# Splitting the second attention's outputs pair by pair, with the sample's queries copied by ScalarE

### Which function is being tuned?

```
h = rms_norm(x); a_q,a_k,a_v, b_q,b_k,b_v, i_q,i_k,i_w = split(h @ w_in)
o_a = stick_breaking(a_q, a_k, a_v)                        # 8 heads of 64
o_b = top-k sparse softmax attention(b_q, b_k, b_v, idx)   # 8 heads of 64
x = x + concat(o_a, o_b) @ w_out
x = x + conv_ffn(rms_norm(x))
```

### What was edited?

The split of tiles 4, 5 and 6 (second attention, pairs 0 to 2) moves into b_phase, behind steps 5, 9 and 13, each right behind the evacuation of its pair, on the 512 prompt columns only. Tile 7 follows ahead of the sample's product with the values. A new step "OS" splits the 32 sample columns of the four tiles with two copies and two subtractions. The high parts of tiles 4 to 7 now lie over memory of the first attention's sample keys and values. The copies of the sample's queries into q_smp move from VectorE's step "W" to ScalarE, as new steps "QS" behind steps 0, 1, 4 and 8.

```diff
 def b_phase():
+    for p in range(PAIRS - 1):
+        after[QB * p + 5] += [("O", PAIRS + p)]
+    for p, j in enumerate((0, 1, 4, 8)):
+        after[j] += [("QS", p)]
     for j in range(9):
         after[j] += [("TOPK", 1)]
...
-    s += [("BV", "s")]
+    s += [("O", KT - 1), ("BV", "s"), ("OS",)]
 def layer_steps(l):
-    s += [("O", j) for j in range(KT // 2, KT)]
...
+            o_high_k = same.enter_context(nc.sbuf_tensor("o_high_k", [P, 2, TOK], F32R))
         ks_t = {"a": ..., "b": ...}
+            o_high_a = same.enter_context(nc.sbuf_tensor("o_high_a", [P, 2, TOK], F32R))
         vs_nat = {"a": ..., "b": ...}
...
         def o_high(j):
-            return act_lo[:, (j + KT // 2) % KT, :]
+            if j < PAIRS:
+                return act_lo[:, j + PAIRS, :]
+            return (o_high_a, o_high_k)[(j - PAIRS) // 2][:, j % 2, :]
+        def o_cols(j):
+            return slice(0, TOK if j < PAIRS else SEQ)
# ScalarE
                 elif k == "O":
-                    act.wait_ge(o_out.sem, o_out.at(l, ("a" if j < PAIRS else "b", "s")))
+                    act.wait_ge(o_out.sem, o_out.at(l, ("a", "s") if j < PAIRS else ("b", j - PAIRS)))
-                    act.activation(o_high(j), o_t[:, j, :], ACT.Copy).then_inc(o_hi.sem, 1)
+                    act.activation(o_high(j)[:, o_cols(j)], o_t[:, j, o_cols(j)], ACT.Copy).then_inc(o_hi.sem, 1)
+                elif k == "QS":
+                    act.wait_ge(r_done.sem, r_done.at(l, ("bq", pair)))
+                    act.wait_ge(o_full.sem, o_full.at(l, ("a", "s")))
+                    for e in range(2):
+                        r = slice(e * HD, (e + 1) * HD)
+                        act.activation(q_smp[r, pair, e, :], q_t[r, q_slot("bq", pair), SEQ:TOK], ACT.Copy)
+                elif k == "OS":
+                    act.wait_ge(o_out.sem, o_out.at(l, ("b", "s")))
+                    act.wait_ge(v_out.sem, v_out.at(l, "b"))
+                    act.activation(o_high_a[:, :, SEQ:TOK], o_t[:, PAIRS:PAIRS + 2, SEQ:TOK], ACT.Copy)
+                    act.activation(o_high_k[:, :, SEQ:TOK], o_t[:, PAIRS + 2:KT, SEQ:TOK], ACT.Copy).then_inc(o_hi.sem, 1)
# TensorE, "wo"
-                                pe.wait_ge(o_split.sem, o_split.at(l, j))
+                                pe.wait_ge(o_split.sem, o_split.at(l, j if j < PAIRS else "s"))
# VectorE, "W" of bq
-                        for pair in (range(2) if p == 1 else [p] if p else []):
-                            for e in range(2):
-                                r = slice(e * HD, (e + 1) * HD)
-                                dve.tensor_copy(q_smp[r, pair, e, :], q_t[r, q_slot("bq", pair), SEQ:TOK])
...
                 elif k == "O":
-                    dve.tensor_tensor(act_hi[:, j, :], o_t[:, j, :], o_high(j).bitcast(F32), ALU.subtract).then_inc(o_split.sem, 1)
+                    c = o_cols(j)
+                    dve.tensor_tensor(act_hi[:, j, c], o_t[:, j, c], o_high(j)[:, c].bitcast(F32), ALU.subtract).then_inc(o_split.sem, 1)
+                elif k == "OS":
+                    dve.wait_ge(o_hi.sem, o_hi.at(l, "s"))
+                    for t0, high in ((PAIRS, o_high_a), (PAIRS + 2, o_high_k)):
+                        ins = dve.tensor_tensor(act_hi[:, t0:t0 + 2, SEQ:TOK], o_t[:, t0:t0 + 2, SEQ:TOK], high[:, :, SEQ:TOK].bitcast(F32), ALU.subtract)
+                    ins.then_inc(o_split.sem, 1)
```

More of the change, by code:

```diff
@@ L370, in trunk @@
         q_smp = sb("q_smp", [P, PAIRS, 2, DEC])
+        with ExitStack() as same:
+            o_high_k = same.enter_context(nc.sbuf_tensor("o_high_k", [P, 2, TOK], F32R))
         ks_t = {"a": sb("ksa_t", [P, PAIRS, KS]), "b": sb("ksb_t", [P, PAIRS, KS])}
+        with ExitStack() as same:
+            o_high_a = same.enter_context(nc.sbuf_tensor("o_high_a", [P, 2, TOK], F32R))
         vs_nat = {"a": sb("vsa", [P, SKB, NH * HD]), "b": sb("vsb", [P, SKB, NH * HD])}
@@ L491, in trunk @@
         bt_out = ev("bt_out", btiles)
-        o_hi = ev("o_hi", list(range(KT)))
-        o_split = ev("o_split", list(range(KT)))
+        o_order = {l: [st[1] if st[0] == "O" else "s" for at, st in steps if at == l and st[0] in ("O", "OS")] for l in range(DEPTH)}
+        o_hi = ev("o_hi", o_order)
+        o_split = ev("o_split", o_order)
         c_tap = ev("c_tap", [(n, f) for f in range(FT) for n in ("ua", "ug")])
@@ L1040, in _ @@
                     j = st[1]
-                    act.wait_ge(o_out.sem, o_out.at(l, ("a" if j < PAIRS else "b", "s")))
+                    act.wait_ge(o_out.sem, o_out.at(l, ("a", "s") if j < PAIRS else ("b", j - PAIRS)))
                     if j == 0:
                         act.wait_ge(tk_done.sem, tk_done.at(l, "s"))
-                    if j == PAIRS:
-                        act.wait_ge(v_out.sem, v_out.at(l, "b"))
-                    act.activation(o_high(j), o_t[:, j, :], ACT.Copy).then_inc(o_hi.sem, 1)
+                    act.activation(o_high(j)[:, o_cols(j)], o_t[:, j, o_cols(j)], ACT.Copy).then_inc(o_hi.sem, 1)
+                elif k == "QS":
+                    pair = st[1]
+                    act.wait_ge(r_done.sem, r_done.at(l, ("bq", pair)))
[8 more added lines that the diff above has]
+                    act.activation(o_high_k[:, :, SEQ:TOK], o_t[:, PAIRS + 2:KT, SEQ:TOK], ACT.Copy).then_inc(o_hi.sem, 1)
                 elif k == "E" and st[1] in ("ua", "ug"):
@@ L1496, in _ @@
                         dve.drain()
-                        if p == 1:
-                            dve.wait_ge(o_full.sem, o_full.at(l, ("a", "s")))
-                        for pair in (range(2) if p == 1 else [p] if p else []):
-                            for e in range(2):
-                                r = slice(e * HD, (e + 1) * HD)
-                                dve.tensor_copy(q_smp[r, pair, e, :], q_t[r, q_slot("bq", pair), SEQ:TOK])
                     else:
```

### What does the profiler show before the change?

One profiled execution on the slowest core, in us unless ns is written; L12 is line 12 of the kernel. 1 busy time (PEld: TensorE's weight loads), 2 busy tenths in 40 slices (PEclk: granted clock), 3 DMA queues, 4 the chain that ended last, 5 costly groups with the idle time before them and its releaser, 6 DMA issues.

```text
span 1689.5 us, 29872 instructions
## 1 busy us (share of the span) xinstructions
PE 1591.6 (94%) x11754; PEld 1471.0 (87%) x11762; DVE 966.1 (57%) x1764; ACT 683.6 (40%) x1296; POOL 631.2 (37%) x346
## 2 busy tenths in 40 slices
PE   6999998888999999999999999978899999999998
PEld 5788886766999999999987888766699999999998
DVE  6657666753666336616767667657365661663461
ACT  4335453543344224314433354534434431442342
POOL 5223331322733433433552333222255343334332
PEclk9999998988999999999999999999999999999999
DMA  6322210111333332233233222111123223323233
GB/s 186 91 82 84 70 39 25 52 45 46 88 87 89 88 88 81 84 95 90 72 86 116 82 69 57 40 43 46 53 63 88 82 83 96 88 81 88 86 88 94
DMA packets 242178, 131.43 MB, mean 78 GB/s; under 512 B 10302, under 2 KB 236590, under 8 KB 242038
## 3 DMA queue, kind: packets, MB, share of 16 engines
q1 hardware_dynamic: 242038, 129.52, 26.9%
HBM read 117.59 MB, written 11.62 MB: 76 GB/s over the span
## 4 chain that ended last, share of the span: by engine, by line
PE 72%; DVE 14%; ACT 6%; issue 3%; DVEq 3%; POOL 2%; ACTq 1%; DMA 0%; SPq 0%
PE g_ps L1168 13%; PE g_ps L1169 13%; PE g_ps L1172 13%; PE a_ps L1169 7%; PE a_ps L1172 7%; PE a_ps L1168 7%; PE a_ps L1261 2%; PE a_ps L1247 1%; POOL w_lo L1687 1%; DVE score L734 1%; PE a_ps L688 1%; DVE a_ps L1663 1%; ACT work L977 1%; DVE top L731 1%; DVE va L1481 1%
## 5 line engine op out<-in xcount | busy, mean ns | idle before, releaser
L1687 POOL TENSOR_TENSOR w_lo<-raw,w_hi 128x1024 fp32r<-128x1024 f32 (+2 forms) x210 | 504.6, 2403 | 710.7 <-ACT w_hi L884 710.7
L1168 PE MATMUL g_ps<-h_hi,w_hi 128*128 128x272 f32 (+1 forms) x1616 | 453.1, 298 | 14.7 <-DVEq L1570 8.8
L1169 PE MATMUL g_ps<-h_lo,w_hi 128*128 128x272 f32 (+1 forms) x1616 | 441.6, 292 | 0.0
L884 ACT ACTIVATE w_hi<-raw 128x1024 fp32r<-128x1024 f32 (+2 forms) x210 | 217.3, 1035 | 452.3 <-PE g_ps L1172 315.6
L1172 PE MATMUL g_ps<-h_hi,w_lo 128*128 128x272 f32 (+1 forms) x1616 | 338.6, 291 | 0.0
L1168 PEld LDWEIGHTS g_ps<-h_hi,w_hi 128*128 128x128 f32 (+1 forms) x1616 | 308.5, 191 | 28.8 <-DVEq L1570 10.7
L1169 PEld LDWEIGHTS g_ps<-h_lo,w_hi 128*128 128x128 f32 (+1 forms) x1616 | 308.4, 191 | 1.2 <-issue 0.5
L1579 DVE SCALAR_TENSOR_TENSOR wts<-work,par,wts 128x546 f32<-128x546 f32 x176 | 201.0, 1142 | 99.2 <-ACT wts L1061 92.1
L1172 PEld LDWEIGHTS g_ps<-h_hi,w_lo 128*128 128x128 f32 (+1 forms) x1616 | 255.9, 190 | 0.0
L1168 PE MATMUL a_ps<-h_hi,w_hi 128*128 128x272 f32 x720 | 194.4, 288 | 0.0
L1169 PE MATMUL a_ps<-h_lo,w_hi 128*128 128x272 f32 x720 | 194.3, 289 | 0.0
(11 more groups left out here) (234 smaller groups left out, 2795.8 us busy)
## 6 DMA issues: line engine op xcount, KB each, us to landing
raw<-in_w_up SPq DMA_DIRECT2D x88, 512.0 KB, 3.8
raw<-in_w_in SPq DMA_DIRECT2D x56, 512.0 KB, 3.8
raw<-in_w_down SPq DMA_DIRECT2D x32, 512.0 KB, 3.7
raw<-in_w_out SPq DMA_DIRECT2D x16, 512.0 KB, 3.8
raw<-in_w_down SPq DMA_DIRECT2D x16, 384.0 KB, 3.5
x_nat<-in_x_prompt SPq DMA_DIRECT2D x4, 512.0 KB, 6.4
strip<-bias_line SPq DMA_DIRECT2D x8, 256.0 KB
out_p_av<-v_nat SPq DMA_DIRECT2D x4, 512.0 KB, 5.6
```

The lines of the kernel that those rows point to most:

```text
L884: act.activation(w_hi[:, n % SPLIT, 0:kt, 0:c], raw[:, n % RAW, 0:kt, 0:c], ACT.Copy).then_inc(hi_done, 1)
L1168: pe.matmul(g[0:c, a, 0:HALF], w_hi[:, s, j, 0:c], xh[:, mov], start=(j == 0), stop=False)
L1169: pe.matmul(g[0:c, a, 0:HALF], w_hi[:, s, j, 0:c], xl[:, mov], start=False, stop=False)
L1687: pool.tensor_tensor(w_lo[:, s, 0:kt, 0:c], raw[:, n % RAW, 0:kt, 0:c], w_hi[:, s, 0:kt, 0:c].bitcast(F32), ALU.subtract).then_inc(lo_done, 1)
```

### How fast was the old version?

| | |
|---|---|
| time, median of 3 runs | 1693.79 us (1690.46 to 1697.04) |
| profiled execution | 1691.3 us, span 1689.5 us |
| PE (TensorE matmul) busy | 1591.6 us, 94% |
| DVE (VectorE) busy | 966.1 us, 57% |
| ACT (ScalarE) busy | 683.6 us, 40% |
| POOL (GpSimd) busy | 631.2 us, 37% |
| chain that ended last | PE 72%, DVE 14%, ACT 6%, issue 3%, DVEq 3%, POOL 2% |

### What was expected?

It took VectorE's order of work, not TensorE, to bound the kernel around the change. The terms 5.2 - 2.7 - 1.2 gave +1.3 us on 1693.8, so 1695 us, between 1688 and 1701.

### Faster or slower?

The kernel needs nearly the same time, 0.24% more.

The changed kernel takes 1698.4 us (median of 20 runs, 1689.7 to 1702.6) against 1693.5 us before (20 runs). The ratio is 1.0024 with a 95% interval of 1.0015 to 1.0033, so it is slower by about 4.1 us, 2.5 to 5.6 us (the two medians lie 4.9 us apart; what follows goes by the ratio).

The account below looks back on a forecast made before the run.

Parts of the forecast that it names:

- Splits: Second attention, VectorE's path: three splits per layer put onto it add 2.6 us per layer, 5.2 us in all.
- the first pair: Behind its evacuation, ahead of the top-k round: VectorE stands still for ScalarE's copy, then splits, about 0.6 plus 0.7 us.
- Second pair: Behind its evacuation: VectorE already waited for such a copy, so only about 0.7 us come on top.
- Third pair: Behind its evacuation: top-k is over there, so half is counted, 0.6 us.
- Query copies: Second attention's first three quarters: sixteen copies of 0.17 us leave VectorE's path, about 2.7 us less over both layers.
- The end of the attention: TensorE waits there for short copies and splits, 0.8 us instead of 1.4 us: 0.6 us less per layer, 1.2 us in all.

### Why was the prediction right in its verdict and short in its sum?

The prediction said 1695 us, between 1688 and 1701, no difference over 0.5%; measured were 1698.4 us, 0.24% more. Its sum was 5.2 us more for three splits set into the attention, 2.7 us less for sixteen query copies taken off VectorE, and 1.2 us less for a shorter end of the attention. The direction of this sum was right (1.3 us slower), the size was not (4.1 us, 2.5 to 5.6). By the ratios of the kernels made for it the terms are 8.5 us more, 4.6 us less and about nothing, 3.9 us in all. So the verdict held in part because the splits and the query copies were both put too low and partly cancel; that is luck. A "step" below is one of the 17 steps of the second attention, measured from its first max-reduction on VectorE to that of the next step; two figures are the two layers.

The main cause of the measured outcome is the three splits placed inside the attention, in VectorE's chain of work. With all four prompt splits put into VectorE's wait for the sample's product with the values, and all else as changed, the kernel took 1688.6 us, 0.9974 of the kernel before instead of 1.0024: the placing costs 8.5 us (about 6.1 to 10.9) and outweighs what the rest of the change gives.

- *Splits, forecast 5.2 us more; measured 8.5 us. This is the term that was mis-sized.* For the first pair, whose split stands behind step 5, it counted VectorE's wait for a copy of 0.6 us and a split of 0.7 us, 1.3 us per layer. Step 5 grew by 2.12 and 2.15 us (5.47 to 7.59 and 5.12 to 7.27): VectorE waited 1.15 us, because ScalarE was still busy with a square of 0.66 us ahead of the copy, and the split took 1.21 us instead of 0.69 us beside GpSimd's subtraction. The prediction left out both: what else ScalarE and GpSimd do at that moment. With that split alone moved to the end, 3.6 us came off (ratio 1.0024 to 1.0003).
- *Second pair, 0.7 us per layer:* step 9 grew from 6.94 to 7.33 and from 6.74 to 7.50 us, so the size was about right there. Step 9 varies, though: from 6.72 to 8.00 us in the eight layers traced without this split, with a mean of 7.34 us, and from 7.33 to 8.58 us in the eight with it, with a mean of 8.02 us.
- *Third pair, 0.6 us per layer:* its own step grew by just that (7.44 to 8.02 and 7.46 to 8.01 us). Yet with this split alone moved to the end 6.6 us came off (1.0024 to 0.9985), six times as much as the 1.1 us of both steps. The prediction added up durations on VectorE and gave TensorE's clock no part. Behind that step TensorE waited 2.44 us for the next exponentials instead of 1.90 us with all splits at the end, and its next four products ran for 1.90 us instead of 1.13 us:

```profile
388.32 1.90 PE L1390 MATMUL a_ps<-k_t,q_t 64*128 64x512 f32 x4 [2.44 <-ACT prob L1030]
```

 in the changed kernel's timeline, and with all four splits at the end

```profile
382.97 1.13 PE L1388 MATMUL a_ps<-k_t,q_t 64*128 64x512 f32 x4 [1.90 <-ACT prob L1028]
```

 The wait was 2.44 or 2.45 us in all eight layers traced with this split there and 1.89 or 1.90 us in all eight without it. The slow products are not as regular: they took longer than 1.13 us in six of the eight with it and in one of the eight without it. In the changed kernel's second layer the wait was the same 2.44 us, and the products took 1.13 us. The granted clock from these products on, first and second layer of the changed kernel (us; busy us and count of TensorE's products, its weight loads, VectorE, ScalarE and GpSimd; granted clock; DMA share and GB/s):

```profile
388.60:391.90 3.30, 2.96 (x10) 1.43 (x10) 1.03 (x4) 0.29 (x2) 1.11 (x2) 0.50 0.00 0
1215.30:1219.00 3.70, 3.54 (x24) 2.80 (x26) 1.89 (x7) 1.48 (x5) 1.14 (x2) 1.00 0.02 7
```

 So the longer wait alone doesn't decide the clock, and that the split brings it on isn't shown.

- *Query copies, forecast 2.7 us less:* with them alone moved the kernel took 1689.2 us, 4.6 us less (interval 2.4 to 6.8). Right in kind; the forecast lies at the low end of the interval.
- *The end of the attention, forecast 1.2 us less:* TensorE's wait there fell from 2.16 to 1.54 us in both layers, the 0.6 us that was counted. In the time it doesn't show: the kernel with the query copies and all splits at the end (0.9974) equals the one with the query copies alone (0.9973), within intervals of about 0.0013 on either side.

How much of the loss is clock? That is TensorE's granted clock, as a share of its full speed. In 49 runs of the kernel before, those at a mean granted clock of 0.979 have a median of 1693.1 us and those at 0.976 one of 1696.3 us, so about 1.1 us go with each 0.001. The changed kernel's median clock is 0.976 and that of the kernel before 0.978. From these I estimate that some 2 us of the 4.1 us are clock and some 2 us the longer chain, less what the query copies give back. That is an estimate: no run held the clock still.

Runs that happen to have the same mean clock agree with it. At 0.976, 0.977 and 0.979 the medians are 1697.3, 1697.1 and 1695.1 us for the changed kernel (4, 3 and 2 runs), 1696.3, 1694.5 and 1693.1 us for the kernel before (8, 8 and 10) and 1688.6, 1688.0 and 1688.3 us with all four splits at the end (1, 2 and 2). So at equal clock the change costs 1.0 to 2.6 us, and the placing of the splits still costs 6.8 to 9.1 us, near the 6.55 us by which steps 5, 9 and 13 grew over both layers. Most of the placing's cost thus looks like VectorE's longer chain and not like clock. Of the 6.6 us that the third split's move took off, only 3.5 us are left at 0.977 (2 runs) and 1.7 us at 0.979 (1 run); the rest goes with the clock. These are few runs, and an equal mean over the whole execution need not be an equal clock around the attention.

The splits' costs, each taken alone, don't add up: the third alone costs 2.0 us, the first two without it 1.9 us (0.9974 to 0.9985), neither of them clear of noise, and all three cost 8.5 us, some 4.6 us more than the two parts (about 1 to 8 us). And with the splits placed behind the top-k round instead of ahead of it, step 5 fell to 6.06 us but the time stayed at 1.0030, at a median clock of 0.974. Why the clock falls in one layer and not in another stays open. The long, slow stretch from step 13 to the output projection was seen in 7 of 8 layers with the third split there and in 2 of 8 without it, so the split goes with the low clock but isn't needed for it.

### What carries over to other kernels?

Work taken from the end of a stage is best put where its engine provably waits: here the 5.91 us in which VectorE idles during the sample's product took all four splits at no cost that the times show, while three steps inside VectorE's chain cost 8.5 us. Before moving an instruction up, look in the timeline at what its engine does next, at which engine it would stand still for, and at what that engine and GpSimd do at that moment. Time saved or lost in one step need not reach the end one for one, so judge a step by the stretch behind it and its granted clock too, in several executions, and compare runs of equal clock.

### What did the runs show of the hardware?

Part of the time of this kernel, whose TensorE is 94% busy, goes with TensorE's granted clock. The stretch from step 13 of the second attention to the output projection took about 35 us at a mean granted clock of 0.90 and 38.5 us at 0.82 with the same 183 products. With the two levels of 1.2 and 2.4 GHz, I estimate from these means that about 7 us of the short stretch and about 14 us of the long one ran at 1.2 GHz. The changed kernel's runs went from 1689.7 us at a mean clock of 0.981 to 1702.6 us at 0.973. The Trainium skill, page "TensorE: Matmul & The Clock Gate", section "What's actually happening", says that the number of slow products at a kernel's start varies from run to run of the same kernel. No run here counts products at the start; that the clock's share differs between executions of one kernel is what these runs show, with means of 0.972 to 0.981 and times 13 us apart.

VectorE's subtraction of 128x512 elements took 0.69 us alone, and 1.21 us where its first 0.66 us fell under a GpSimd subtraction. The other overlapped ones in these traces fit: overlaps of 0.32, 0.46, 0.56, 0.58 and 0.67 us gave 0.87, 1.00, 1.10, 1.13 and 1.22 us. Each time the split ended 0.54 to 0.55 us after GpSimd did.
